# Transposing the normalised blocks by DMA instead of on TensorE

**Trace summary.** The page is one execution under the profiler, slowest core; times in us unless marked ns, Lnnn a source line. Parts: engine busy times, 40 slices in busy tenths (PEclk is TensorE's granted clock), DMA queues, the critical chain, the costliest instruction groups (busy, mean ns, idle before and its releaser), DMA issues.

```text
span 1417.3 us, 27454 instructions; the slowest of 8 cores (1404.3 to 1417.3 us)
## 1 busy us (share of the span) xinstructions
PE 1248.2 (88%) x9886; PEld 696.0 (49%) x9886; DVE 571.1 (40%) x1051; ACT 731.8 (52%) x1276; POOL 131.1 (9%) x184
## 2 busy tenths in 40 slices
PE   2448999899899899899888866999999999999993
PEld 1326457457457557556464542444555444444441
DVE  4844331422432432433444444960347511233366
ACT  5720677677678777777665566343332211111143
POOL 0010100100200100210101141000000000000000
PEclk9999999999999999999999975999999999999997
DMA  7772000000300000300000063222336204344023
GB/s 205 244 142 33 1 1 2 1 2 2 46 2 2 2 1 2 46 2 2 1 2 1 1 79 42 30 31 30 42 74 124 45 1 60 98 81 60 1 105 134
DMA packets 64194, 63.06 MB, mean 44 GB/s; under 512 B 2880, under 2 KB 53440, under 8 KB 64064
## 3 DMA queue, kind: packets, MB, share of 16 engines
q0 software_dynamic: 49920, 25.17, 13.9%
q1 hardware_dynamic: 14144, 36.13, 7.9%
HBM read 78.07 MB, written 8.39 MB: 61 GB/s over the span
## 4 chain that ended last, share of the span: by engine, by line
PE 72%; DVE 10%; issue 6%; ACT 5%; DMA 4%; POOL 3%; DVEq 0%; ACTq 0%; SPq 0%; POOLq 0%
PE psall L561 27%; PE psall L479 13%; PE psall L528 9%; PE psall L485 9%; PE psall L501 7%; PE psall L572 4%; DMA sb_xt<-x 3%; ACT sb_P L668 3%; POOL sb_P L441 3%; DVE sb_V L794 2%; DVE sb_KT L791 2%; DVE sb_QT L791 1%; ACT sb_junk L708 1%; DVE sb_xs L767 1%; DMA sb_wK<-w_in 1%
## 5 line engine op out<-in xcount | busy, mean ns | idle before, releaser
L668 ACT ACTIVATE sb_P<-psall,sb_bias 128x256 bf16<-128x256 f32 (+4 forms) x850 | 522.3, 663 | 215.6 <-PE psall L501 210.8
L528 PE MATMUL psall<-sb_V,sb_P 128*128 128x130 bf16 x3192 | 281.5, 223 | 40.1 <-POOL sb_P L441 27.2
L561 PE MATMUL psall<-sb_hT_own,sb_wh 128*128 128x512 bf16 x1280 | 296.4, 381 | 0.0
L528 PEld LDWEIGHTS psall<-sb_V,sb_P 128*128 128x128 bf16 x3192 | 212.7, 99 | 119.1 <-issue 66.7
L561 PEld LDWEIGHTS psall<-sb_hT_own,sb_wh 128*128 128x128 bf16 x1280 | 123.7, 98 | 141.1 <-issue 4.8
L501 PE MATMUL psall<-sb_QT,sb_KT 64*128 64x512 bf16 (+3 forms) x1060 | 182.0, 340 | 0.3
L695 ACT ACTIVATE sb_tA<-psall 128x512 bf16<-128x512 f32 x96 | 57.3, 597 | 222.1 <-PE psall L561 218.5
L441 POOL TENSOR_TENSOR sb_P<-sb_P,sb_trim 128x256 bf16<-128x256 bf16 x128 | 87.9, 687 | 680.3 <-ACT sb_P L668 680.2
L794 DVE CAST sb_V<-psall 128x512 bf16<-128x512 f32 x64 | 44.2, 691 | 176.1 <-PE psall L485 176.1
L791 DVE CAST sb_KT<-psall 128x512 bf16<-128x512 f32 x64 | 44.2, 690 | 130.4 <-PE psall L479 130.4
L479 PE MATMUL psall<-sb_hT_own,sb_wK 128*128 128x512 bf16 x256 | 76.9, 406 | 19.9 <-DMA sb_wK<-w_in 9.7
(11 more groups left out here) (117 smaller groups left out, 1008.4 us busy)
## 6 DMA issues: line engine op xcount, KB each, us to landing
sb_xt<-x SPq DMA_DIRECT2D x32, 512.0 KB, 5.0
sb_wh<-w_in POOLq DMA_DIRECT2D x24, 512.0 KB, 9.9
sb_o_n<-x SPq DMA_DIRECT2D x8, 512.0 KB, 10.0
sb_YA<-x SPq DMA_DIRECT2D x8, 512.0 KB, 9.2
out<-sb_o_n SPq DMA_DIRECT2D x16, 256.0 KB, 2.3
out<-sb_YA SPq DMA_DIRECT2D x16, 256.0 KB, 2.1
sb_wK<-w_in POOLq DMA_DIRECT2D x4, 512.0 KB, 7.4
sb_wQ<-w_in POOLq DMA_DIRECT2D x4, 512.0 KB, 9.5
```

The costliest lines, as they stand in the source:

```text
L528: mm = e.matmul(reg, lhsT=P[n % NP][:, m, i * 128:(i + 1) * 128], rhs=V[p % 2][:, bi, :], start=fresh[ob], stop=False, skip_group_check=True)
L561: mm = e.matmul(bank(b), lhsT=wt[:, dc, c4 * 128:(c4 + 1) * 128], rhs=srcT[:, dc, tg * 512:(tg + 1) * 512], start=(dc == 0), stop=(dc == 7))
L668: ex = e.activation(out=P[n % NP][:, :, a:b], in_=S[:, :, a:b], func=AF.Exp, scale=0.125, bias=bias[:, col:col + 1])
```

**Timings so far.**

- time, median of 3 runs (lowest, highest): 1415.48 us (1411.74, 1437.55)
- profiled execution: its own time: 1418.3 us
- its span on the slowest core: 1417.3 us
- busy: PE, PEld, DVE, ACT, POOL: 88%, 49%, 40%, 52%, 9%
- busy from 0 to 40 us: PE, DVE, ACT: 10.41, 20.79, 23.26 us
- busy from 40 to 80 us: PE, DVE, ACT: 18.92, 31.95, 30.30 us
- share of the 16 DMA engines from 0 to 40, and 40 to 80 us: 0.72, 0.79

**Task.**

```python
def rms_norm(x, g, eps=EPS):
    xf = x.astype(jnp.float32)
    y = xf * lax.rsqrt(jnp.mean(xf * xf, axis=-1, keepdims=True) + eps)
    return (y * g.astype(jnp.float32)).astype(x.dtype)

    h = rms_norm(x, norm_g[l])
    proj = jnp.einsum('bsd,dc->bsc', h, w_in[l])
    q, k, v, z_a, u, vb, z_b, g_a, g_b = jnp.split(proj, split_idx, axis=-1)
    ...
    x = x + jnp.einsum('bsd,de->bse', merged, w_out[l])
return rms_norm(x, final_g)
```

**Change tried.** TensorE no longer transposes the normalised blocks, and the copies out of PSUM are gone. SyncE issues a DMA transpose from each `xs` buffer straight into `hT`, in the same queue as the loads of `x`: before the load of block t it waits for the normalised block t - 5 and transposes that. A normalised block may be overwritten when its transpose has completed (semaphores `s_ht`, one for each of the two buffers). What waited for the copies now waits for the 32 transposes (`ht_all`).

```diff
-        def ht_done(eng, t):
-
-            if t % 2 == 0:
-                eng.wait_ge(s_hta, t // 2 + 1)
-            else:
-                eng.wait_ge(s_htd, t // 2 + 1)
+        def ht_all(eng):
+
+            for i in range(2):
+                eng.wait_ge(s_ht[i], 16 * NOWN)
...
         def sp_program():
...
-            for t in range(NB):
+            for t in range(NB + NX):
                 if t >= NX:
+
                     e.wait_ge(s_xs, t - NX + 1)
-                e.dma_start(out=xt[t % NX][:], in_=x_d[t * 128:(t + 1) * 128, :]).then_inc(s_x[t % NX], 16)
+                    ht, lb = hT_blk(t - NX)
+                    e.dma_start_transpose(out=ht[:, :, lb * 128:(lb + 1) * 128],
+                                          in_=xs[(t - NX) % 2][:]).then_inc(s_ht[(t - NX) % 2], 16)
+                if t < NB:
+                    e.dma_start(out=xt[t % NX][:], in_=x_d[t * 128:(t + 1) * 128, :]).then_inc(s_x[t % NX], 16)
...
         def pe_program():
             e = nc.tensor
             e.wait_ge(s_const, 64)
-            for t in range(NB):
-                e.wait_ge(s_xs, t + 1)
-                if t >= 4:
-                    ht_done(e, t - 4)
-                for dc in range(8):
-                    mm = e.transpose(tbank(t % 4)[:, dc, :], xs[t % 2][:, dc * 128:(dc + 1) * 128], ident[:])
-                mm.then_inc(s_tp, 1)
-
...
         def act_program():
...
-                if 0 <= i - 3 < NB and (i - 3) % 2 == 0:
-                    evict(i - 3)
...
         def dve_program():
...
                 if t >= 2:
-                    e.wait_ge(s_tp, t - 1)
+                    e.wait_ge(s_ht[t % 2], 16 * (t // 2))
...
-                if 0 <= i - 3 < NB and (i - 3) % 2 == 1:
-                    evict(i - 3)
```

More of the change, by code:

```diff
@@ L262, in build_nc @@
         s_xs = semaphore("s_xs")
-        s_tp = semaphore("s_tp")
-        s_hta = semaphore("s_hta")
-        s_htd = semaphore("s_htd")
+        s_ht = [semaphore("s_ht%d" % i) for i in range(2)]
         s_lamp = semaphore("s_lamp")
@@ L406, in pool_program @@
             e = nc.gpsimd
-            e.wait_ge(s_hta, NOWN)
-            e.wait_ge(s_htd, NOWN)
+            ht_all(e)
             for b_ in range(2):
@@ L644, in root @@
                 e.activation(out=st0[:, c4 + 2:c4 + 3], in_=st0[:, c4 + 1:c4 + 2], func=AF.Sqrt).then_inc(s_rt, 1)
[L646 to L650, removed]
             for i in range(NB + 3):
```

**Outcome.**

| | before | after |
|---|---|---|
| time, median (lowest, highest) | 1416.15 us (1411.74, 1437.55) | 1447.27 us (1444.62, 1453.31) |
| profiled execution, slowest core's span | 1417.3 us | 1451.7 us |
| mean span of the eight cores | 1410.4 us | 1440.5 us |
| mean over the cores: all of `hT` stands | 85.4 us | 113.1 us |
| first key projection starts | 93.9 us | 126.3 us |

A forecast was written before the change was run, and what follows sets the result against it. Engines and loads were taken to share the opening stage's limit; the change adds a round trip through two buffers: 47 us for 31 blocks plus 3 for the last landing, 1415 + 50 = 1465 us; predicted 1468 us, range 1425 to 1555.

The forecast's parts named there:

- The evictions and TensorE's transposes were hidden: Opening stage: PE transposes and evictions were overlapped, so removing them shows at the stage's end as little more than one tile.
- A round trip through two buffers: Opening stage: one of two normalised-block buffers frees only when its transpose lands; 3.65 us a block, 1.5 us more than before.
- worse case: Opening stage: transposes cut into 1024 pieces take 4.4 us of every engine, in the way of loads; 1500 us in total.
- The sizes of that round trip: Opening stage, two blocks: 5.0 us landing, 1.3 normalising, about 1 small steps and issue; 7.3 us, adding 47 us over 31 blocks.
- The 3 us for the last landing: End of the opening stage: waiting for the last transpose to land adds 3 us.
- the sum: Whole kernel: 1415 us plus 50 us for the opening stage, giving 1465 us.
- The 68 ns: Opening stage: assumed DMA engine time for each small transpose packet, taken from the small packets of the other queue.
- The 85 us: Opening stage: what transposes cut into 1024 small pieces would add in all by delaying the loads, giving 1500 us.
- The case on the other side: Opening stage: transposes land in 3.4 us and freed evictions give back most; 10 to 20 us more at most, about 1430 us.

**Why the direction was right and the size too large.**

The main cause of the measured 31 us: the transposes were moved from TensorE, where they were hidden, to the DMA engines, which were already at 0.80 of their time with the loads. With both, the share is 1.18 (it counts overlapping packets), a transpose takes 4.2 to 4.8 us to land, and with only two buffers of normalised blocks VectorE waits for that landing, 52 us in all on the slowest core. A block takes 2.9 us in place of 2.1 us, and `hT`, the transposed input, stands 27.7 us later; the first projection then waits 4.8 us longer for its weights. Two edits of the changed kernel separate the two parts, by the mean time at which `hT` stands (85.4 us before, 113.1 us changed). Four buffers of normalised blocks alone: 103.0 us. Loads of a quarter of the bytes alone: 93.4 us. Both: 83.4 us. So the buffers are worth 10 us with either size of load, and the loads' bytes 20 us with either number of buffers. With whole loads and four buffers, 17.6 of the 27.7 us remain, and there the transposes and the loads hold each other up in SyncE's queue: the issue of a transpose, 1.22 us with two buffers, takes 1.84 us (1.22 us again with four buffers and the loads cut to a quarter), and the load behind it, which VectorE needs four blocks later, goes out that much later. Three things stay open. The kernel before was not run with loads of a quarter, so the 20 us hold some that any kernel would gain from smaller loads; 2 to 3 us of them are only an earlier first block. No run separates what of the loads is in the way: their bytes in the DMA engines, in memory, or their places in the queue. And more load buffers were not tried.

Point by point:

- **The evictions and TensorE's transposes were hidden, so removing them frees little.** Right, as far as the traces show; no run removes them alone. In 50 us of the stage VectorE's work fell by 16 us and ScalarE's by 17 us, in part because fewer blocks passed, and it became waiting. On the chain before the change, TensorE's transposes stand once, for the last block, and the copies out of PSUM for some 2.6 us in all; the last of each:

```profile
86.55 1.03 PE psall L457 x8
87.67 0.70 DVE sb_hT_oth L773
```

- **A round trip through two buffers sets the pace.** Right: four buffers took every wait for a landing off VectorE and 10.1 us off the stage; the kernel then took 1435.6 us. But it was only the first limit. Behind it stood the traffic of loads and transposes together, which the forecast had only as a worse case.
- **The sizes of that round trip: 5.0 us for landing, 1.3 us for normalising, about 1 us for small steps, so 3.65 us a block and 47 us more.** This is the step that was mis-sized. Landing was 4.2 to 4.8 us. The small steps measured about 0.1 us: the issue already lies in the landing time, the square, the root and the reciprocal of a block are done while VectorE waits, and the chain shows 0.04 us between a landing and the next normalise pass. Two blocks take 5.8 us, not 7.3 us, and the stage lost 27.7 us, not 50 us. That the landing came near is in part luck: 5.0 us is that of a load of 512 KB, and beside loads of a quarter a transpose landed in 3.1 to 3.4 us. The 3 us for the last landing were right as a landing (3.1 us on the slowest core), but the last block's transposes and copy on TensorE and VectorE, which it replaces, had taken 2.1 us.
- **The waiting for the first weights was not in the sum.** It grew by 4.8 us. The constants' loads, 1 MB, stand behind the last transposes in the queue and now run beside the weights. With them put back ahead of the last transposes the wait fell from 13.3 to 7.4 us, and the kernel took 1440.8 us in one execution.
- **The worse case: 1024 pieces at 68 ns, 4.4 us of every engine per transpose.** The number of pieces was right (1056 packets each), the price wrong: with four buffers and loads of a quarter a packet took at most 33 ns, so the 66 pieces on each engine take at most 2.2 us. The 68 ns were those of another queue with other transfers. The 85 us that the forecast added for this case are not worked out from the 4.4 us, which over 32 transposes would be 141 us of each engine.
- **The case on the other side: landing in 3.4 us, about 1430 us.** With loads of a quarter the landing was 3.1 to 3.4 us and the kernel took 1433.5 us in one execution. It needs a smaller load beside the transposes, which the kernel doesn't have.

The Trainium skill ("Advanced Engine Details and Errata", section "X-Bar Transpose (TRN2)") says that transposing DMAs on this chip are as fast as ordinary ones. The traces here do not settle it, since no run has transposes alone. With four buffers, loads and transposes together moved 301 GB/s at a share of 1.14, where loads alone had moved 243 GB/s at 0.80. With the loads cut to a quarter, when about two thirds of the bytes are transposes, it was 176 GB/s at 0.98, fewer bytes for the packets' time. The Trainium skill ("VectorE: DVE Perf Modes", section "The three transpose paths") gives 1309 ns for a 128x128 transpose by DMA. For a block of eight such pieces that would be an estimate of 10.5 us one after another; here the measurement decides, and eight landed together in 3.1 us at the least.

**What to carry to other kernels.**

Before work is moved from an engine to the DMA engines, read their share in that very stage: it stood at 0.80, and the transposes brought half as many bytes again (256 KB beside each load of 512 KB), in packets of under 512 bytes. Work that is hidden on an engine with time to spare can cost more on a busy resource: here the hidden transposes came to cost 31 us. A synchronous step that becomes a DMA needs buffers for the whole time until it lands, and after the buffers are there the next limit should be known as well: here nearly two thirds of the loss lay behind them. One part of it is easily overlooked: a DMA put ahead of a load in the same queue delays that load by its issue time.

**What the runs showed of the hardware beyond that.**

- Giving the loads their own queue, issued by GpSimd, made both kinds slower: transposes landed after 5.3 to 6.1 us with two buffers (4.2 to 4.8 us with the shared queue) and 9.7 to 14.4 us with four (5.4 to 5.6 us), and with four buffers the engines moved 144 GB/s on the slowest core at a share of 1.17. The kernels took 1477.1 and some 1492 us. Why sharing between two queues costs so much was not tested; GpSimd's queue is of another kind than SyncE's (software_dynamic and hardware_dynamic in the rows of the queues), and no run separates that from the sharing.
- SyncE's time to issue a transpose is not fixed: with four buffers it was 1.22 us beside loads of a quarter, 1.84 us beside whole loads, and up to 5.1 us in the median beside GpSimd's loads. A long issue in SyncE's queue hung on the loads beside it, not on SyncE's own work.
- TensorE did nothing for the first 137 us of the changed kernel's slowest core, where it had transposed before. No price of that is seen: the granted clock was 1.00 (the level of 2.4 GHz) from there to 180 us, and the first stretch of the projection took 22.79 us on the chain, against 24.16 us before, when the granted clock was 0.94 to 0.95 from 105 to 121 us.
